# Memory keys and values projected at the start of a two-block transformer kernel, with a weight ring of four places

### Which function is being tuned?

```
def first_block(x, c, ctx, c_ctx, ...):
    for l in range(DEPTH):                        # 2
        ml, mc = _modulation(c, ...), _modulation(c_ctx[None], ...)
        lat, cx = lat + ffn1(lat), cx + ffn1(cx)
        # mixer of cx first: its scan states start the scan of lat;
        # in the last layer cx gives only the states
        ...
def second_block(x, mem, ...):
    proj = rmsnorm(x, g_mix) @ w_in               # attention, convolution, memory queries, gates
    mkv = rmsnorm(mem, g_mem) @ w_mem_kv
    k_m, v_m = split(mkv, 2)                      # k_m is normalised again, by heads
    o_mem = softmax(q_m @ k_m.T * 128 ** -0.5) @ v_m
    ...                                           # gated merge, w_out, then a mixture of 32 experts
```

### Which lines change?

The five memory stages go to the front of the plan, between the first eight `ada`. Their results get a tile of their own, `kmv` (8 KB to a partition), and the ring gives one place for it: `RING` becomes 4. Layer 1 keeps its order, without the memory stages. On ACT's queue the memory rows and `ones` are now issued ahead of the context stream.

```diff
-RING = 5
+RING = 4
...
-    plan = [("square", 1, p, "h") for p in range(4)]
-    plan += sum(ada(0, 0, 8), []) + [("sum", 1, "h"), ("norm", 0, 1, 0), ("consts",)]
+    first = [("ada", 0, i) for i in range(8)]
+    mem = [("mem", j) for j in range(4)]
+    plan = [("memload",), ("msquare",)] + first[:2] + [("msum",), ("mnorm",)] + first[2:4] + [mem[0], first[4], ("turn", 0, 0)]
+    plan += [("square", 1, p, "h") for p in range(4)] + [first[5], mem[1], first[6], first[7], mem[2], ("turn", 0, 1)]
+    plan += [("sum", 1, "h"), mem[3], ("norm", 0, 1, 0), ("consts",)]
...
-    mem = [("mem", j) for j in range(4)]
-    plan += [("memload",), v0, ("sum", 1, "h"), ("norm", 1, 1, 1), ("msquare",), v1, ("msum",), u0, ("mnorm",), ("vnorm", 1, 0), u1]
+    plan += [v0, ("sum", 1, "h"), ("norm", 1, 1, 1), v1, u0, ("vnorm", 1, 0), u1]
...
-    plan += [("cturn", 0), ("cdecay", 1), og1, ("cturn", 1), ("gout", 1, 0), ("cdecay", 2), ("cstate", 0), mem[0]]
-    plan += [("cturn", 2), ("cdecay", 3), ("cstate", 1), ("cinter", 0), mem[1], ("cturn", 3), ("cstate", 2), ("cinter", 1)]
-    plan += [mem[2], ("cstate", 3), ("cinter", 2), ("cinter", 3), ("osquare", 1, 0), ("osum", 1, 0)]
-    plan += project(1, 0) + [("sum", 0, "uv"), mem[3], ("norm", 1, 0, 2)]
+    plan += [("cturn", 0), ("cdecay", 1), og1, ("cturn", 1), ("gout", 1, 0), ("cdecay", 2), ("cstate", 0)]
+    plan += [("cturn", 2), ("cdecay", 3), ("cstate", 1), ("cinter", 0), ("cturn", 3), ("cstate", 2), ("cinter", 1)]
+    plan += [("cstate", 3), ("cinter", 2), ("cinter", 3), ("osquare", 1, 0), ("osum", 1, 0)]
+    plan += project(1, 0) + [("sum", 0, "uv"), ("norm", 1, 0, 2)]
...
+        kmv = sb("kmv", [P, KD, L])
...
-        km = x[:, 0:4, L:T2]
+        km = kmv[:, 0:4, :]
...
                         elif s:
-                            act.wait_ge(ctx_in, 32)
+                            act.wait_ge(ctx_in, 16)
...
-                    elif kind == "memload":
-                        act.wait_ge(fb_slab, at.slab[plan.index(("down", 1, 1, 0, 3, 2))] + 1)
-                        act.dma_start(hid[:, 0:KD, :], a["memx"]).then_inc(mem_in, 16)
                     elif kind == "msquare":
-                        act.wait_ge(mem_in, 16)
+                        act.wait_ge(mem_in, 32)
...
+            act.dma_start(hid[:, 0:KD, :], a["memx"]).then_inc(mem_in, 16)
+            act.dma_start(ones[:], a["ones"]).then_inc(mem_in, 16)
             act.dma_start(x[:, :, L:T2], a["ctx"]).then_inc(ctx_in, 16)
-            act.dma_start(ones[:], a["ones"]).then_inc(ctx_in, 16)
```

More of the change, by code:

```diff
@@ L1247, in first @@
                                 last = nc.tensor.matmul(ps[:, 7, L:L + P],
-                                                        x[:, 4 + 2 * j + slot // 2, L + (slot % 2) * P:L + (slot % 2) * P + P],
+                                                        kmv[:, 4 + 2 * j + slot // 2, (slot % 2) * P:(slot % 2) * P + P],
                                                         pt[:, u % 2, j * P:j * P + P], start=(j == 0), stop=(j == nb - 1))
@@ L1389, in first @@
                         if j < 2:
-                            dst = x[:, 2 * j:2 * j + 2, L:T2]
+                            dst = kmv[:, 2 * j:2 * j + 2, :]
                         else:
-                            dst = x[:, 4:8, L:T2].rearrange("p (t j) c -> p t j c", t=2)[:, :, j - 2, :]
+                            dst = kmv[:, 4:8, :].rearrange("p (t j) c -> p t j c", t=2)[:, :, j - 2, :]
                         nc.scalar.activation(dst, ps[:, b, :].rearrange("p (c n) -> p c n", c=2), ACT.Copy).then_inc(ev_a, 1)
```

### What does the profiler show before the change?

How to read it: one execution, slowest core, us unless ns; L and a number is a source line. 1 busy time by engine, 2 the same in 40 slices (tenths; PEclk the granted TensorE clock), 3 DMA queues, 4 the chain that set the end, 5 groups by cost and what they waited for, 6 DMA issues and landing times.

```text
span 3190.1 us, 36555 instructions
## 1 busy us (share of the span) xinstructions
PE 2931.9 (92%) x16262; PEld 2420.2 (76%) x16262; DVE 748.3 (23%) x1556; ACT 531.9 (17%) x770; POOL 120.7 (4%) x192
## 2 busy tenths in 40 slices
PE   6999999999999999999999999799989998666765
PEld 4878888888888788788888888688878887443332
DVE  1200134431434110100014333310055313111110
ACT  1200231123211110100033125110012321100000
POOL 0000011200211000000001210000000000000000
PEclk8999999999999999999999999899989998788887
DMA  8666443344334666654444443244423335799997
GB/s 307 223 252 261 150 154 129 122 152 152 139 133 138 222 226 222 243 198 152 155 152 145 137 154 119 92 159 144 160 106 121 105 108 220 330 432 431 431 429 333
DMA packets 74306, 641.20 MB, mean 201 GB/s; under 512 B 8096, under 2 KB 13344, under 8 KB 22560
## 3 DMA queue, kind: packets, MB, share of 16 engines
q1 hardware_dynamic: 68720, 631.27, 52.6%
q10 hardware_dynamic: 5424, 7.53, 0.7%
HBM read 637.72 MB, written 1.05 MB: 200 GB/s over the span
## 4 chain that ended last, share of the span: by engine, by line
PE 84%; DMA 12%; ACT 2%; DVE 2%; issue 1%; ACTq 0%; POOL 0%; DVEq 0%
PE ps L970 40%; PE ps L993 17%; DMA work<-in_w_moe 10%; PE ps L1158 6%; PE ps L1004 3%; PE ps L981 2%; PE ps L1184 2%; PE ps L950 2%; PE ps L847 2%; PE ps L1057 1%; PE ps L866 1%; DMA ones<-in_ones 1%; DMA ring<-in_w_moe 1%; PE ps L1165 1%; PE ps L1140 0%
## 5 line engine op out<-in xcount | busy, mean ns | idle before, releaser
L970 PE MATMUL ps<-h,ring 128*128 128x256 f32 x6016 | 1319.0, 381 | 6.2 <-ACT h L1342 6.2
L970 PEld LDWEIGHTS ps<-h,ring 128*128 128x128 f32 x6016 | 1141.6, 191 | 174.7 <-issue 18.9
L993 PE MATMUL ps<-work,ring 128*128 128x256 f32 x2464 | 540.6, 380 | 0.0
L993 PEld LDWEIGHTS ps<-work,ring 128*128 128x128 f32 x2464 | 465.4, 190 | 69.6 <-issue 6.6
L1583 DVE TENSOR_TENSOR work<-work,ps 128x512 f32<-128x512 f32 (+1 forms) x153 | 87.9, 575 | 858.0 <-PE ps L970 797.0
L1158 PE MATMUL ps<-h,ring 128*128 128x256 f32 x928 | 207.8, 383 | 6.6 <-DVE h L1589 6.6
L1158 PEld LDWEIGHTS ps<-h,ring 128*128 128x128 f32 x928 | 176.9, 192 | 34.8 <-issue 11.5
L847 PE MATMUL ps<-work 128*32 128x256 f32 x1536 | 119.3, 479 | 76.6 <-DMA work<-in_w_moe 70.0
L1583 DVE TENSOR_TENSOR work<-work 128x128 f32<-128x128 f32 (+6 forms) x464 | 158.6, 394 | 48.0 <-ACT eb L1370 24.9
L1309 ACT ACTIVATE work<-ps 128x512 f32<-128x512 f32 x77 | 45.9, 597 | 737.7 <-PE ps L970 737.6
L2183 POOL TENSOR_TENSOR work<-work 128x128 f32<-128x128 f32 x168 | 100.0, 633 | 1754.7 <-ACT work L1368 1754.7
(11 more groups left out here) (254 smaller groups left out, 1797.5 us busy)
## 6 DMA issues: line engine op xcount, KB each, us to landing
ring<-in_w SPq DMA_DIRECT2D x182, 1024.0 KB, 4.8
work<-in_w_moe SPq DMA_DIRECT2D x32, 4096.0 KB, 23.7
ring<-in_w_in SPq DMA_DIRECT2D x80, 1024.0 KB, 4.8
ring<-in_w_ada SPq DMA_DIRECT2D x72, 1024.0 KB, 5.9
ring<-in_w_moe SPq DMA_DIRECT2D x16, 4096.0 KB, 24.6
ring<-in_w SPq DMA_DIRECT2D x56, 896.0 KB, 4.6
ring<-in_w_out SPq DMA_DIRECT2D x16, 1024.0 KB, 4.7
ring<-in_w_mem SPq DMA_DIRECT2D x4, 1024.0 KB, 4.7
```

What stands on the lines that cost most here:

```text
L970: last = nc.tensor.matmul(ps[:, b, c * L:c * L + L], w[:, k * L + c * P:k * L + c * P + P], h[:, k, cols], start=(k == 0), stop=(k == KD - 1))
L993: last = nc.tensor.matmul(ps[:, b, c * L:c * L + L], w[:, k * L + c * P:k * L + c * P + P], hid[:, k0 + k, :], start=(k0 + k == 0 and c == 0),
```

### What were the times without the change?

| | |
|---|---|
| Median of three runs | 3192.03 us |
| The profiled execution | 3192.05 us |
| Its span on the core | 3190.1 us |
| PE busy | 2931.9 us, 92% |
| Mean granted clock of PE | 0.955 |
| Slab loads `ring<-in_w` | 1 MB, 4.8 us from issue to landing |

### What did the forecast say?

PE, busy 92% of the span, was taken as the bound, so its idle and half-clock places count. Start 17.3 - layer 1 14.7 + ring 0.2 = +2.8 us on 3192.05: forecast 3195 us, range 3187 to 3202 (own range 3190 to 3199).

### Faster or slower?

Run time stayed within half a per cent, up by 0.16%.

| | before | after |
|---|---|---|
| Median | 3192.00 us (17 runs, 3191.11 to 3194.05) | 3197.07 us (17 runs, 3194.24 to 3202.76) |
| Profiled execution, its span | 3192.05, 3190.1 us | 3197.07, 3195.1 us |
| Mean granted clock of PE | 0.955 | 0.957 |

The ratio of after to before, measured side by side, is 1.0016, with a 95% interval of 1.0009 to 1.0024. The kernel became 5.1 us slower, which is within 0.2%. The forecast was 3195, with a range of 3187 to 3202.

The account below looks back on a forecast made before the run.

Parts of the forecast that it names:

- the start: Before the first gate: moved memory work delays the gate from 44.58 to 64.4 us; loss 17.3 us, bounds 14.7 and 20.8.
- the ring: Before layer 1's first gate: four ring places instead of five cost 0.2 us, bounds 0 and 1.
- the chain: Layer 1's chain of heads: removing three memory slabs gains 6.0 us, bounds 3.4 and 8.7, depending on PE's clock.
- the norm: Layer 1's last norm: without the fourth memory slab 5.2 us, less 2.5 for a cold start; gain 2.7 us.
- the prediction's first rival: Layer 1's chain: the clock never comes back, 3.4 us won instead of 6.0; 3197.5 us, chance 0.25.
- The reading of the two queues as turns by row: DMA at the start: SP's and ACT's queues alternate row by row; memory lands at 14.2 us, `ones` at 16.9.
- It starts warm, which gives back 2.5: First gate after the moved start: PE at full clock there, which takes 2.5 us off the 19.8 us delay.
- Square and sum: Layer 1, behind the second z slab: without the memory's square wait and sum PE continues earlier; gain 6.0 us.
- If the clock returns after the second burst: Layer 1's chain, middle case taken for the forecast: 2.7 us lost to half clock, 6.0 won.
- If it never returns: Layer 1's chain, lower bound: 5.3 us lost to half clock, 3.4 won.
- By both the chain would stay cold throughout: Layer 1's chain: two Trainium skill warnings, on idle gaps and on transposes, read as half clock throughout; lower bound 3.4 us.

Follow-up runs that it names:

- experiment 1: Kernel before with a ring of four places instead of five and nothing else; 3190.15 us against 3192.51, ratio 0.9990.
- experiment 5: Kernel after with the context stream issued ahead of the memory rows and `ones` on ACT's queue; 3204.24 us, ratio 1.0035 to the kernel before.
- experiment 4: Kernel after with matmuls whose result nobody reads put into the waits of layer 1's chain; 3193.11 us, ratio 1.0002 to the kernel before.
- 6: Kernel after with idle multiplications in all of PE's waits of 1.6 us and more between first gate and experts; 3183.46 us, ratio 0.9969 to the kernel before.
- experiment 2: Kernel after with five ring places, `kmv` laid over a work area and the memory attention reading `x`; 3192.86 us, ratio 1.0006 to the kernel before.
- 10: Kernel after with four `ada` ahead of the memory's sum, and `ada` 4, the turn and `ada` 5 before the first memory slab; 3190.39 us, ratio 0.9998.
- 8: Kernel before with four ring places, memory slabs moved to other waits in layer 1, idle multiplications in waits left; 3173.59 us, ratio 0.9938.
- 7: Kernel before with idle multiplications in its own waits, where the memory slabs leave any; 3179.05 us, ratio 0.9955.
- 3: Kernel before without any memory stage, the memory attention reading the context stream; 3176.55 us, ratio 0.9948.
- 9: Kernel before with five ring places, memory slabs moved to other waits in layer 1, no idle multiplications; 3186.53 us, ratio 0.9979.

### Why was the prediction right or wrong?

It had the side and the main mechanism, what the moved work costs at the start against what its removal gives in layer 1: +5.1 us measured against +2.8. That the total came so near is in part luck. In the profiles the start cost 1.7 us more than forecast, the ring 1.4 more, and the chain gave 2.7 less; the norm gave 0.8 more, and 2.8 us came off in the second block, which no step had. In the chain the profiled execution is the prediction's first rival, the clock that never comes back (forecast 3.4 us won, measured 3.3); that rival's 3197.5 us is next to the measured 3197.07. Step by step:

- **The start.** "So the gate starts at 64.4 instead of 44.58: 19.8 us later": it was 64.75. The landings too (14.2 and 16.9 forecast, 14.0 and 16.65 measured), the sum's start (19.0, measured 18.6), its end at 24.7 (25.1) and the first slab (28.1, measured 28.5). The reading of the two queues as turns by row, which carried this, is shown by experiments 1 and 5 and by the packet counts; the rule of the Trainium skill, "DMA: Bandwidth & Descriptors", section "Queues, rings and completion order", agrees with them. What failed is "It starts warm, which gives back 2.5": the wait of 2.24 us in front of the gate was followed by a fall of the clock, a shorter one than before, and 1.15 came back. The loss was 19.0 instead of 17.3. Of the six profiles with this wait at the start, after and experiments 4, 5 and 6 show the fall (15.7 us for 64 records), and 2 and 10 start warm as forecast (14.4).
- **Square and sum.** Forecast 6.0, measured 20.1 - 14.1 = 6.0.
- **The chain.** "If the clock returns after the second burst ... 6.0 won. If it never returns ... 3.4 won." Both happen. From `cturn` 1 to the output sum, 33.79 us before, the kernel after took 30.49 in its profile, so 3.3 won, at 0.50 from the first wait on. The variants whose chain has the same instructions took 27.83, 27.82, 27.90 (experiment 5) and 27.84 us: 5.9 to 6.0 won. What the step had wrong is that it took one of the two for certain: the same instructions gave both. No kernel was profiled twice, so that one kernel does both from execution to execution is argued and not shown, and why the clock comes back in some is open. The warning of the Trainium skill, "TensorE: Matmul & The Clock Gate", "HAM oscillation — how this bites in real kernels", agrees with the profile of after. "By both the chain would stay cold throughout" took it further than it goes: its example is a loop whose waits are longer than its bursts, which holds here for the first wait alone (5.88 us, against 1.79 to 2.60 later), and in the four others the clock came back within the chain. No run parts the transposes from the rest. That the clock, and not the waits themselves, takes the missing part is shown by experiment 4 (8.4).
- **The last norm.** Forecast 2.7 net (5.2 less 2.5 of cold start): measured 5.2 less 1.7, 3.5 net.
- **The ring of four**, the step that failed in size: "the gate's slab now loads after the first of these ends, at 1359.1, and lands at 1363.9", worth 0.2 us, bounds 0 and 1. The order of events was right, the duration wrong: the 4.8 us is a median over 182 loads, and here the slab goes out while the last `ada` slabs are still on their way. The gate came 6.3 us after the issue in after's profile, and the ring cost 1.6 us, confirmed by experiment 2. From the first of the two `turn` to the gate it is 7.14 to 7.27 us in the four profiles with five places. With four places it is 7.72, 7.83 and 7.78 in experiments 1, 5 and 10 (4.8 to 4.9 us from the issue to the gate), 8.81 in after and 9.80 in experiment 4, where 2.9 us of half clock follow; where PE is warm it is 2.3 to 4.1 us more than with five (6 and 8 against 7). So the price lies between 0.5 and several us, and the bound of 1 was too low.
- **What no step had**: the ring's size also sets how long SP's queue competes with ACT's at the start (experiment 1, 3.3 us), which a price for the ring alone must count. In the kernel after the context lands at 24.4 us, 11.8 us before ACT gets to its squares, so there it gives nothing.

In sum, start +19.0, clock phases on the way -0.5, ring +1.6, square and sum -6.0, chain -3.3, norm -3.5, and +0.5 of small steps in layer 1, make 7.8; the second block takes 2.8 of it, and 5.0 are left. These numbers are of one execution of each kernel. Between its runs the kernel after varies by 8.5 us and the kernel before by 2.9, over 17 runs each; with the waits filled the spread is 4.6 and 1.7 us, over only six and five runs. That the place of the half clock makes the spread is argued from the profiles of the variants: experiment 4's profile, a slow one, lost 4.4 us to it ahead of the chain. The ring of four is not the whole of it, since experiment 2 with five places has three runs at 3199. After's own slowest runs (3200 to 3203) have no profile, so what they lose and where stays open.

The change as made puts 31 us of work into a start where PE's idleness hides 12, and takes 12.8 to 16 from layer 1, because half of the slabs' time there had stood in waits that open again without them. Experiments 3 and 9 show both sides: the removal gave 16.0 us with the start untouched, and the slabs cost 6.2 less than in before when they stand in the longer waits, two of them before `wo`.

### What carries over to other kernels?

Price a moved filler by what it overhangs the wait that it fills, in both places, and add what the opened wait does to PE's clock; 31 us of work were worth 16 in layer 1 and cost 19 at the start. Look for the longest wait first (here 12 us before `wo`), and put throw-away matmuls into the waits that are left: that alone gave 14 us in either kernel. Take a landing time from rows where as many loads stand in the queue as in the place that you price, not from the page's median.

### What did the runs show of the hardware?

- Two DMA queues share by rows (150 packets and 151 from 12 to 15 us before, 1.10 MB and 0.15), so a load in 1 KB rows next to one in 8 KB rows is slow: 27.6 us for 1 MB, 19.2 where the other queue ran dry sooner, 12.3 for the memory's 1 MB in 8 KB rows.
- A deeper ring can make the start slower: with five places instead of four the squares of the context stream started 3.3 us later.
- The same instructions don't always get the same clock. The same chain of short bursts stayed at 0.50 behind its first wait in one profiled execution, and the clock came back once in four others, each of another kernel, 2.7 us apart.
- A wait of 2.24 us before a gate was followed by 0.57 in the next four us in after and by 1.00 in experiments 2 and 10. With throw-away matmuls in the chain's waits the clock stood at 1.00 from 2015 to 2034 us (experiment 4), where it was 0.50 without them.
